# A fused decoder layer: the last mixer steps of the third tile moved into the first slots of the expert loop

## The edit

The preamble loses its last steps: the ends of both mixers of tile 2 (squares, roots, norms, gates) and six steps of the search of part 1, its exponentials and its publishing. VectorE and ScalarE take them up inside slots 0 to 3 of expert tile 0 (TAIL_OF_DVE, TAIL_OF_ACT), and the search goes on in slots 2 to 49. Two small tensors get other places for that: hstat a place at the end of memory, and gain and bias of the retention norm are loaded a second time into xT_b. From expert tile 2 on, the load of the mixed rows is issued by ScalarE at the start of a tile instead of by SyncE. The products of the mixers' output (L672 to L683, L761 to L772) go in another order: both heads of a pair, which lie in different halves of the rows, one directly behind the other.

```diff
--- before.py
+++ after.py
@@ -46,9 +46,11 @@
 ROUTE_PE_STEPS = 30
 HEAD_ORDER = "ggg" "rrrr" "gggg" "rrrr" "gggg" "rrrr" "gg" "r" "gggg" "r" "gg" "r" "g" "r" "g" "rg" "rg" "r"
 LAST_ORDER = ("ggg" "rrrr" "gggg" "rrrr" "q" "g" "qqqqqqqq" "ggg" "qq" "g" "q" "r" "qqqqqqqq" "r" "q"
-              "qssqssrqssqssrqssqssqssq" "e" "p" "q" "g" "r" "ss" "gg" "ss" "g" "ss" "g" "s" "r"
-              "ss" "gg" "s" "r" "g" "ss" "r" "s" "g" "r" "s" "g" "r" "e" "p" "g" "r")
-FIRST_SEARCH, FIRST_EXP, FIRST_PUBLISH = (2, 46), {19: 2, 40: 3}, {25: 2, 47: 3}
+              "qssqssrqssqssrqssqssqssq" "e" "p" "q" "g" "r" "s" "gg" "ss" "g" "s" "g" "s" "r"
+              "ss" "gg" "s" "r" "g" "r" "g")
+TAIL_OF_ACT = {0: "gr", 1: "r", 2: "gr"}
+TAIL_OF_DVE = {0: "r", 1: "gr", 2: "g", 3: "r"}
+FIRST_SEARCH, FIRST_EXP, FIRST_PUBLISH = (2, 50), {7: 1, 24: 2, 43: 3}, {12: 1, 31: 2, 51: 3}
 GLA_AT = (0, 0.7, 1.4, 3, 3.3, 4.3, 5.3, 7, 7.3, 8.3, 9.3, 10, 11, 12, 13, 14, 14.5, 15, 16, 17.5, 18.3, 19, 20)
 RET_AT = (0, 1, 2, 3, 4, 5, 6, 7, 8, 9, 10, 10.5, 11, 14, 15, 17.5, 18.5, 19, 20)
 ACT_BEHIND, DVE_BEHIND, SP_BEHIND = 2, 3, 4
@@ -226,10 +228,10 @@
                 r[name] = memory.put(f"r_{name}{tag}", shapes[name])
         return r
 
-    ring = Memory(nc, m["at_rows"])
+    ring, tail = Memory(nc, m["at_rows"]), Memory(nc, max(s.offset, g.offset))
     m["early"] = ret("_h", ring, [(ring, "ropeA rqk kz rT rqx att v gate o"),
-                                  (Memory(nc, m["at_h_ring"] + 4 * D), "cen sq"), (Memory(nc, m["at_xn_cur"]), "mix hstat"),
-                                  (Memory(nc, m["at_junk_b"]), "rope"), (Memory(nc, m["at_diag"]), "hg")])
+                                  (Memory(nc, m["at_h_ring"] + 4 * D), "cen sq"), (Memory(nc, m["at_xn_cur"]), "mix"),
+                                  (Memory(nc, m["at_junk_b"]), "rope"), (Memory(nc, m["at_diag"]), "hg"), (tail, "hstat")])
     assert ring.offset <= m["at_rows"] + 8 * RR * D
     zone = Memory(nc, m["at_gaT"])
     m["late"] = ret("_p", Memory(nc, base), [(zone, "ropeA rqk kz rT rqx att v gate cen sq o hstat"),
@@ -237,7 +239,8 @@
     m["late"]["xT"] = Memory(nc, m["at_xrow"]).put("xT_p", [P, 2, KC, P])
     assert zone.offset <= g.offset - 4 * D * CHUNK_BUFS
     assert base + 4 * KC * 512 * 3 <= scratch
-    assert max(s.offset, g.offset) <= nc.sbuf_top, (s.offset, g.offset, nc.sbuf_top)
+    m["hg_again"] = Memory(nc, m["at_xT_b"]).put("hg_again", [P, 2, DV])
+    assert tail.offset <= nc.sbuf_top
     return m
 
 
@@ -418,6 +421,9 @@
         for c in range(CHUNK_BUFS, CHUNKS):
             load_chunk(0, c)
         load_x(5)
+        sp.wait_ge(sem["q_ps"], 4)
+        for i, n in enumerate(("ret_norm_gain", "ret_norm_bias")):
+            sp.dma_start(m["hg_again"][:, i, :], io[n][0:1, :].to_broadcast([P, DV])).then_inc(sem["hg_again_in"], 16)
         keep_rows(3)
         store_gla(2)
         store_ret(2)
@@ -497,8 +503,6 @@
         sp.dma_start(skT[:], io["subkeys_T"].rearrange("d (n j) -> d n j", j=NK)).then_inc(sem["sk_in"], 16)
 
         for t in range(EARLY, TILES - 1):
-            sp.wait_ge(sem["cur"], t + 1)
-            load_mixed(t + 1)
             store(t - 1)
             sp.wait_ge(sem["stored"], 16 * t)
             load_residual(t + 1)
@@ -672,15 +676,17 @@
             if not meta:
                 pe.wait_ge(sem["att_g"], t)
                 pe.wait_ge(sem["S_mid"], t + 1)
-                for h in range(HEADS):
-                    rs = slice(DK * (h % 2), DK * (h % 2) + DK)
-                    vc = slice(P * (h % 2), P * (h % 2) + P)
-                    o = att_ps[h % 2][:, P * (h // 2):P * (h // 2 + 1)]
-                    mm(o, att_g[:, h, :], v_g[:, P * h:P * (h + 1)], start=True, stop=False)
-                    mm(o, gqs[rs, h // 2, 0, :], S_prev[rs, h // 2, vc], start=False, stop=False)
-                    last = mm(o, gqs[rs, h // 2, 1, :], S_mid[rs, h // 2, vc], start=False, stop=True)
-                    if h >= 2:
-                        last.then_inc(sem["og_ps"], 1)
+                for p in range(PAIRS):
+                    o = [att_ps[e][:, P * p:P * (p + 1)] for e in range(2)]
+                    for e in range(2):
+                        h = 2 * p + e
+                        mm(o[e], att_g[:, h, :], v_g[:, P * h:P * (h + 1)], start=True, stop=False)
+                    for c, state in enumerate((S_prev, S_mid)):
+                        for e in range(2):
+                            rs = slice(DK * e, DK * (e + 1))
+                            last = mm(o[e], gqs[rs, p, c, :], state[rs, p, P * e:P * (e + 1)], start=False, stop=(c == 1))
+                            if p == PAIRS - 1 and c == 1:
+                                last.then_inc(sem["og_ps"], 1)
             yield
 
             if not meta:
@@ -762,14 +768,16 @@
                 pe.wait_ge(sem["att_r"], t)
                 pe.wait_ge(sem["rqx"], t)
                 pe.wait_ge(sem["R_new"], t)
-                for h in range(HEADS):
-                    rs = slice(DK * (h % 2), DK * (h % 2) + DK)
-                    vc = slice(P * (h % 2), P * (h % 2) + P)
-                    o = two[h % 2][:, P * (h // 2):P * (h // 2 + 1)]
-                    mm(o, r["att"][:, h, :], r["v"][:, P * h:P * (h + 1)], start=True, stop=False)
-                    last = mm(o, r["rqx"][rs, h // 2, :], R_prev[rs, h // 2, vc], start=False, stop=True)
-                    if h >= 2:
-                        last.then_inc(sem["or_ps"], 1)
+                for p in range(PAIRS):
+                    o = [two[e][:, P * p:P * (p + 1)] for e in range(2)]
+                    for e in range(2):
+                        h = 2 * p + e
+                        mm(o[e], r["att"][:, h, :], r["v"][:, P * h:P * (h + 1)], start=True, stop=False)
+                    for e in range(2):
+                        rs = slice(DK * e, DK * (e + 1))
+                        last = mm(o[e], r["rqx"][rs, p, :], R_prev[rs, p, P * e:P * (e + 1)], start=False, stop=True)
+                        if p == PAIRS - 1:
+                            last.then_inc(sem["or_ps"], 1)
             yield
             yield
             yield
@@ -1111,7 +1119,14 @@
             if n == at.exp:
                 exponentials(T)
 
+        def load_mixed(t):
+            act.wait_ge(sem["cur"], t)
+            act.dma_start(xn_next[:].unsqueeze(1), mixed.rearrange("t p d -> p t d")[:, bass.ds(t, 1), :])\
+                .then_inc(sem["mixed_in"], 16)
+
         def tile(t, at=None, mixing=None, first=False):
+            if at is not None and not at.streamed:
+                load_mixed(t + 1)
             if not first:
                 act.wait_ge(sem["g_cur"], PARTS * (t + 1))
             for n in range(SLOTS):
@@ -1128,6 +1143,8 @@
                 A(diag[:, n % DR, :], fold, ACT.Copy, scale=coef[:, one]).then_inc(sem["diag"], 1)
                 if n == FINAL_ROOT_AT and not first:
                     final_root(t - 1)
+                for which in TAIL_OF_ACT.get(n, "") if first else "":
+                    next(steps[which])
                 if first and n in FIRST_EXP:
                     exponentials_of(FIRST_EXP[n])
                 if at is not None:
@@ -1162,7 +1179,7 @@
                 yield
 
         steps = dict(g=gla(EARLY), r=ret(EARLY), q=first_route())
-        part = iter(range(2))
+        part = iter(range(1))
         for which in LAST_ORDER:
             if which == "e":
                 exponentials_of(next(part))
@@ -1368,9 +1385,12 @@
                 dve.wait_ge(sem["hrstd_r"], t)
                 V.tensor_tensor(heads(cen[:]), heads(cen[:]), hstat[:, 16:20].unsqueeze(2).to_broadcast([P, HEADS, DV]), ALU.mult)\
                  .then_inc(sem["scaled_r"], 1)
+                hg = m["hg_again"] if t == EARLY else r["hg"]
+                if t == EARLY:
+                    dve.wait_ge(sem["hg_again_in"], 32)
                 for i, op in enumerate((ALU.mult, ALU.add)):
                     dve.wait_ge(sem["scaled_r"], 3 * t - 2 + i)
-                    V.tensor_tensor(heads(cen[:]), heads(cen[:]), r["hg"][:, i:i + 1, :].to_broadcast([P, HEADS, DV]), op)\
+                    V.tensor_tensor(heads(cen[:]), heads(cen[:]), hg[:, i:i + 1, :].to_broadcast([P, HEADS, DV]), op)\
                      .then_inc(sem["scaled_r"], 1)
                 dve.wait_ge(sem["scaled_r"], 3 * t)
                 dve.wait_ge(sem["gate_r"], t)
@@ -1518,23 +1538,26 @@
             V.tensor_copy(g_cur[:, slots], g_next[:, slots]).then_inc(sem["g_cur"], 1)
 
         def tile(t, at=None, mixing=None, first=False):
-            if not first:
+            if first:
+                dve.wait_ge(sem["R_new"], EARLY + 1)
+            else:
                 dve.wait_ge(sem["dot"], SLOTS * t)
             V.tensor_copy(xn_cur[:], xn_next[:]).then_inc(sem["cur"], 1)
             dve.wait_ge(sem["cur"], t + 1)
-            rest = spread(ROUTE_YIELDS * 2 + 1, range(*FIRST_SEARCH)) if first else {}
```

(9 more changed lines are left out.)

## The computation

```python
h = h + token_mixers(rmsnorm(h, norm1_gain), ...)   # GLA heads and RetNet heads, chunkwise, then @ w_out
h = h + peer(rmsnorm(h, norm2_gain), w_q, subkeys, u, v)
h = rmsnorm(h, final_gain)
...
# in peer, for each token: 8 heads, 128 x 128 keys, the best 16 of each head
q = (xt @ w_q).reshape(t, 8, 2, 128)
s = jnp.einsum('thcd,hcnd->thcn', q, subkeys)
s_top, i_top = lax.top_k(s, 16)
cand = s_top[:, :, 0, :, None] + s_top[:, :, 1, None, :]
best, pos = lax.top_k(cand.reshape(t, 8, 256), 16)
g = jax.nn.softmax(best, axis=-1)
act = jax.nn.gelu(jnp.einsum('td,thkd->thk', xt, u[idx]), approximate=False)
return jnp.einsum('thk,thkd->td', g * act, v[idx])
...
# the retention heads end in a layer norm of each head, times a gate; the GLA heads in an RMS norm
o_ret = head_layernorm(o_ret, ret_gain, ret_bias) * jax.nn.silu(rg)
```

## The kernel as it stood

| | before |
|---|---|
| time, median of 3 | 3025.77 us (3023.04 to 3030.93) |
| the profiled execution: time, span | 3023.93 us, 3021.9 us |
| TensorE busy | 2360.8 us (78%) |
| VectorE busy | 1918.5 us (63%) |
| ScalarE busy | 1217.2 us (40%) |
| GpSimd busy | 1286.8 us (43%) |
| DMA over the span | 1179.77 MB, mean 390 GB/s |
| chain that ended last | DMA 41%, TensorE 36%, issue 7%, VectorE 6% |

### Profiler output for the unedited kernel

The page is one execution under the profiler, slowest core; times in us unless marked ns, Lnnn a source line. Parts: engine busy times, 40 slices in busy tenths (PEclk is TensorE's granted clock), DMA queues, the critical chain, the costliest instruction groups (busy, mean ns, idle before and its releaser), DMA issues.

```text
span 3021.9 us, 39086 instructions
## 1 busy us (share of the span) xinstructions
PE 2360.8 (78%) x12702; PEld 886.9 (29%) x12702; DVE 1918.5 (63%) x4604; ACT 1217.2 (40%) x3592; POOL 1286.8 (43%) x1092
## 2 busy tenths in 40 slices
PE   7997999989999838766886678667776677666675
PEld 4563455323354213311241125111421133111111
DVE  1247657956568825885578656875587558854544
ACT  3225656644434414333333343333433343333333
POOL 0002333434333415455445544554445454555563
PEclk9998999989999869866897789778986798767756
DMA  6167999999999999999999999999999999999997
GB/s 245 47 223 301 379 372 348 406 425 425 409 405 397 355 381 427 426 426 426 427 426 427 426 417 426 427 426 418 425 427 420 424 414 426 427 413 427 427 427 317
DMA packets 174202, 1179.77 MB, mean 390 GB/s; under 512 B 19089, under 2 KB 20258, under 8 KB 41650
## 3 DMA queue, kind: packets, MB, share of 16 engines
q0 software_dynamic: 147456, 1073.81, 85.6%
q1 hardware_dynamic: 26546, 103.48, 8.8%
HBM read 1165.68 MB, written 11.53 MB: 390 GB/s over the span
## 4 chain that ended last, share of the span: by engine, by line
DMA 41%; PE 36%; issue 7%; DVE 6%; ACT 3%; POOL 3%; SPq 2%; POOLq 0%; ACTq 0%; DVEq 0%
DMA rows<-in_peer_uv,idx_cur 39%; PE bank L867 13%; PE bank L548 11%; PE bank L793 4%; PE bank L817 3%; POOL rows L528 3%; DVE rows L1529 3%; SPq L495 1%; ACT diag L1128 1%; ACT coef L1124 1%; DMA wrv_h<-in_wrv 1%; ACT acts L1122 1%; DVE topi L1412 1%; PE bank L658 1%; DMA xn_next<-mixed_dram 1%
## 5 line engine op out<-in xcount | busy, mean ns | idle before, releaser
L528 POOL DMA_INDIRECT rows<-in_peer_uv,idx_cur x1024 | 1257.2, 1228 | 1498.5 <-PE bank L867 1150.3
L867 PE MATMUL bank<-rows,diag 64*64 64x512 f32 x8192 | 1400.2, 770 | 578.3 <-ACT diag L1128 558.3
L1529 DVE SCALAR_TENSOR_TENSOR rows<-rows,xn_cur 128x1024 f32<-128x1024 f32 x1024 | 1251.2, 1223 | 781.8 <-DMA rows<-in_peer_uv,idx_cur 779.0
L1122 ACT ACTIVATE acts<-dots 128x1 f32<-128x1 f32 x1024 | 206.6, 202 | 1309.2 <-DVE rows L1529 1295.1
L867 PEld LDWEIGHTS bank<-rows,diag 64*64 64x64 f32 x8192 | 278.5, 156 | 1551.4 <-issue 1539.3
L1128 ACT ACTIVATE diag<-cst,coef 128x64 f32<-128x64 f32 x1024 | 356.0, 348 | 103.3 <-PE bank L867 6.9
L1124 ACT ACTIVATE coef<-acts,g_cur 128x1 f32<-128x1 f32 x1024 | 301.5, 294 | 33.2
L817 PEld LDWEIGHTS bank<-xT_b,w_q 128*128 128x128 f32 x1280 | 154.5, 197 | 68.1 <-issue 60.0
L817 PE MATMUL bank<-xT_b,w_q 128*128 128x128 f32 x1280 | 170.1, 288 | 0.0
L517 POOL COPY idx_cur<-idx_next 128x16 uint32<-128x16 uint32 x64 | 29.5, 461 | 208.1 <-DVE idx_next L1490 207.8
L817 PEld LDWEIGHTS bank<-xT_b,stream 128*128 128x128 f32 x768 | 89.4, 192 | 30.0 <-issue 28.0
(11 more groups left out here) (229 smaller groups left out, 1823.9 us busy)
## 6 DMA issues: line engine op xcount, KB each, us to landing
stream<-in_peer_w_q SPq DMA_DIRECT2D x48, 512.0 KB, 7.7
rows<-in_peer_uv,idx_cur POOLq DMA_INDIRECT x1024, 14.5
stream<-in_w_out SPq DMA_DIRECT2D x24, 512.0 KB, 8.1
w_q<-in_peer_w_q SPq DMA_DIRECT2D x4, 2048.0 KB, 45.1
xrow<-in_x SPq DMA_DIRECT2D x8, 512.0 KB, 9.9
h_ring<-in_x SPq DMA_DIRECT2D x8, 512.0 KB
out_dram<-h_ring SPq DMA_DIRECT2D x8, 512.0 KB, 7.9
w_out<-in_w_out SPq DMA_DIRECT2D x1, 4096.0 KB, 36.6
```

The lines of the kernel that those rows point to most:

```text
L528: pool.indirect_dma_start(out=rows[:, n % RR, :], out_offset=None, in_=io["peer_uv"], in_offset=bass.IndirectOffsetOnAxis(ap=idx_cur[:, n: ...
L867: product = mm(o_ps[r][HALF * i:HALF * (i + 1), :], diag[toks, n % DR, :], rows[toks, n % RR, D + BANK * i:D + BANK * (i + 1)], start=(n = ...
L1122: A(acts[:, one], dots[:, one], ACT.Gelu).then_inc(sem["gelu"], 1)
L1529: V.scalar_tensor_tensor(rows[:, n % RR, 0:D], rows[:, n % RR, 0:D], 1.0, xn_cur[:], ALU.mult, ALU.mult, accum_out=dots[:, n:n + 1]).then_ ...
```

## Measured

Faster: a run takes 0.64% less time than it did.

The changed kernel takes 3006.52 us (median of 4 runs, 3004.89 to 3007.72); the kernel before took 3024.67 us beside it (3023.04 to 3030.93). The ratio is 0.9936 with a 95% interval of 0.9919 to 0.9953: 18 us faster, and under the range of the prediction.

What follows compares the result with a forecast made beforehand. Prediction: the seam waits for mixer tile 2, TensorE is busy throughout from 380 to 540 us, later DMA is full. Losing 0 to 2 us and recovering 4 to 7 nets about 4.5 us: 3021 us, range 3010 to 3031.

Steps and rivals of the forecast that it cites:

- the seam between preamble and loop: Between preamble and expert loop: most of a 14 us earlier start ends in a wait at slot 4; 0 to 2 us lost.
- The term for the products: Mixers' output products in the loop: overlapping half-height passes save at most 2 us a GLA tile, likelier 1, while TensorE limits.
- The recoverable slack: Expert loop before 540 us: TensorE falls behind DMA less, recovering 0.03 and 0.05 of 80 us, some 6 us.
- Two waits: At the seam: gathers of slots 6 and 7 still wait for mixed_r; most of the 14 us waits at slot 4.
- The delay of the tail: Tail in slots 0 to 3, sharing ScalarE with Gelu and VectorE with dots: mixed_r near 250 instead of 246 us.
- The claim that no steady tile waits for the mixed rows: Later expert tiles: no steady tile waits for the load of the mixed rows; no time given.
- the other queue moves nothing: Load of the mixed rows from ScalarE's queue: moves nothing in the run time.

## Afterwards

### Why the prediction was wrong

The change made the kernel 18 us faster (ratio 0.9936, 0.9919 to 0.9953), and the prediction had 3021 us in a range of 3010 to 3031 us with 0.62 on no change. The main cause of the measured outcome is the new order of the mixers' output products. Alone, on the kernel before, it gave 3009.03 us, 16.0 us less; taken out of the changed kernel it left 3020.37 us, 13.9 us more. It works in two places: ahead of the expert loop, where it needs the moved search beside it to count, and inside the loop. The prediction had it only inside the loop, and it expected the seam between preamble and loop to bring nothing. Below, the tail is the last squares, roots, norms and gates of the third tile's mixers, which the change moves into slots 0 to 3, and the search is the part of the routing's top-16 search that it moves into slots 2 to 49.

- **The seam was taken for a small loss and was the largest gain; this is the step that failed.** The prediction kept the transposes of the mixed rows, which TensorE does at slot 4, near 261 us, because they need a load that follows the end of the mixer tail, and so counted 0 to 2 us lost. In the kernel before that load was not what held them: it was issued at 248.32 us and had landed at 254.7 us, and TensorE, busy without a pause from its first expert product at 250.22 us, came to the transposes at 261.16 us without a wait. In the changed kernel TensorE began its expert products 20.8 us earlier and had slots 0 to 3 done; now the load was the limit, and the transposes came at 248.41 us after a wait of 6.17 us. The product of slot 4 came at 253.02 instead of 263.90 us, 10.9 us earlier. That lead stays, as TensorE has no idle time from there to slot 100 in the kernel before and 1.69 us in the changed one; at the end of expert tile 0 the lead is 15.7 us. With the old order of the products it is 5.4 us at slot 4, so about half of the 10.9 us is the products'.
- **The term for the products was mis-sized.** The prediction took them as 1 to 2 us a GLA tile, a part of 4 to 7 us in all, from rows in which two half-height passes last 0.48 us; from the start of one row to the next it is 0.33 us. Measured, a GLA tile's 24 passes went from 4.23 to 2.57 us, 1.66 us a tile, inside that estimate; the full passes are part of it, four in 0.64 us where two took 0.42 us, as they now stand in fours. With the products alone the lead grew by 1.7 us for each of the first four GLA tiles and hardly for the last two, behind which DMA is the limit. What the term left out is larger. The retention mixer's 16 passes went from 3.33 to 2.13 us, and across expert tile 1, with six of them, the same kernel's lead grew from 7.1 to 12.7 us. And both mixers' products ahead of the loop were left out: with the new order put beside the other moves, the end of the mixer tail came 4.7 us earlier.
- **The recoverable slack was capped too low.** The prediction counted 0.03 and 0.05 of 80 us of unused DMA, 6 us, before 540 us. It left out the 80 us ahead of these, where the kernel before moved 378 GB/s at a share of 0.96 and the changed one 415 GB/s at 1.01 in the same window, and all of expert tile 1, which is not full of DMA either: 0.98 from 700 to 1040 us in both kernels.
- **Two waits were read rightly.** The prediction said that the gathers of slots 6 and 7 still wait for the end of the mixer tail and that part of the early start ends in a wait at slot 4. The gather of slot 6 left only 2.8 us earlier, and of the 20.8 us by which the first expert product was earlier, 10.9 us were left behind the wait.
- **The delay of the tail was there, and hidden.** Its end was forecast near 250 instead of 246 us and came at 243 us. The tail in the slots takes 19.0 us behind the last state update where it took 15.3 us, 3.7 us more, close to the forecast of 4 us; but the state update itself came 6.5 us earlier, with the faster products and fewer search steps in front of it, and the prediction had put nothing there. With the tail put back into the preamble and the search left in the slots the kernel took 3001.84 us, and the tail 11.0 us: this part of the change costs some 5 us.
- **The moved search helped, and the prediction gave it no term of its own.** Alone it gave a ratio of 0.9974, 7 to 8 us. It takes an exponential's table load from between two roots, and the tail shrinks from 15.3 to 10.9 us. Put back into the preamble of the changed kernel it cost 1.9 us, with runs that overlap.
- **The claim that no steady tile waits for the mixed rows overlooked one.** The profile's 42.1 us wait for them was there to be seen; it is one wait, at 1073 to 1115 us, in expert tile 2, behind 8 MB of weights in SyncE's queue. The conclusion that the other queue moves nothing stands nearly: VectorE then waits 26.9 us for the residual, still in that queue, and with the load put back on SyncE the kernel took 3003.66 us, 2.9 us less. The runs overlap a little, so the sign of this last difference leans on the traces.

What the runs support, from the kernel before: products 14 to 16 us, search 2 to 8 us with one of the other parts missing or in the way and an estimated 10 us beside the products and a whole tail (3001.84 us for 3009.03 us with the products alone, plus the 3 us of the load), tail -5 us, load by ScalarE -3 us. The parts are not independent and don't add up exactly. Products and search depend on each other most: in the kernel with both, the tail whole and the load on ScalarE, TensorE's slot 4 came 13.0 us earlier, where the products alone gave 0.1 us and the search alone 6.3 us. How the two share the seam in the changed kernel itself was not taken apart further.

### What to carry to other kernels

Where small matmuls use half of the rows each, put those on different halves directly behind one another and count every tile of every stage that does so: 1.2 to 1.7 us a tile were saved here, and they came through where TensorE had no idle time and hardly where DMA was the limit. When a loop is to start earlier, find the engine that is the limit behind the start, and ask of its first operation that depends on the moved signal whether it waits for it now. Here TensorE did not, so 20.8 us of earlier first work were worth 10.9 us to it although the signal moved by only 2.8 us. Don't read such a lead at an engine that runs ahead: at VectorE's dot product of slot 20 it looked like 1.1 us. Leaving the tail whole in the preamble (signal 12.1 us earlier) was still better than interleaving it. And when a load is moved to another queue, look at what else waits behind the same transfers in the old one.

### What the runs showed of the hardware

- Four half-height float32 passes of 64x128 on alternating halves took 0.32 us, as long as two on one half; passes of full height next to each other took 0.16 us each in fours and 0.21 us each in twos.
- A queue's DMA issue can last: SyncE's queue was at the last three transfers of w_q (2 MB each) for 40.32 us and at the 1 MB of keys for 13.75 us, while the DMA engines, with the gathers on them, were at a share of 1.02, and whatever stood behind them in that queue, however small, waited. A store of 512 KB issued behind them landed after 40.3 us; a load of 512 KB from ScalarE's queue, with the 4 MB of w_out under way from SyncE's, landed after 9.7 us.
- In the kernel with the products alone TensorE idled 2.95 us for a late chunk of keys, and the 16 passes behind it took 3.59 us instead of 2.02 us; the granted clock from 200 to 225 us was 0.93, in the kernel before 1.00. The wait cost 1.57 us on top of itself. In the changed kernel the transposes and the four passes behind the wait of 6.17 us took 1.94 and 2.95 us; without a wait, in the kernel with the tail put back, 1.09 and 1.88 us.
- Three table loads of ScalarE, 1.28 us each, began 1.65 and 1.54 us apart with one activation between each two (235.76, 237.41 and 238.95 us, kernel before).
